# A decoder block on one core: memory projections moved into the cross attention's program, two score buffers for its first four tiles, and merges amid the weight splits of the mixing stage

## The diff under test

The memory stage is gone. Its work stands at the head of the cross attention's block and uses buffers that are free there: the memory rows lie in `xr`, their turned form in `q_t`, the key weights in `p_t`, the value weights in two buffers of the norm, and the sums in `acc` and `s_ps`. Turns of x stand between the parts of the projections; the splits of the weights stand between those of x. The first four tiles have a loop of their own, where the scores alternate between `s_ps` and `acc`, and `probs` is doubled. The loads of the norm's gain and shift go behind the weights. In the mixing stage four weight splits of VectorE instead of six stand before the first merge.

```diff
+    def cut_lo(self, eng, start=0, end=None):
...
                         dve.tensor_tensor(w_lo[:, k, :], held.raw[:, k, :], f32(w_hi[:, k, :]), ALU.subtract)\
                             .then_inc(w_ready, 1)
-                cut_weights(0, 6)
-                for t in range(2):
-                    merge_weights(t, 0, t, s)
-                    merge(t, t, s)
-                    rest(t, t)
-                    if t == 0:
-                        cut_weights(6, MIX // P)
+                cut_weights(0, 4)
+                merge_weights(0, 0, 0, s)
+                merge(0, 0, s)
+                cut_weights(4, 5)
+                rest(0, 0)
+                cut_weights(5, MIX // P)
+                merge_weights(1, 0, 1, s)
+                merge(1, 1, s)
+                rest(1, 1)
                 dve.wait_ge(norm.loaded, 32)
                 n = tile(0, 0, 0, s.n, first=True)
...
-                for k in range(MIX // P):
+                for k in range(5):
                     act.activation(w_hi[:, k, :], held.raw[:, k, :], ACT.Copy).then_inc(w_hi_ready, 1)
                 weights(0, 0)
+                for k in range(5, MIX // P):
+                    act.activation(w_hi[:, k, :], held.raw[:, k, :], ACT.Copy).then_inc(w_hi_ready, 1)
                 cut(0, 0)
                 weights(1, 1)
...
+def stage_cross(nc, ident, x_dram, mem, w_ck, w_cv, w_cq, w_co, ln_g, ln_b, *y_drams):
...
-        probs = st.sb("probs", [P, MH, MEM])
+        probs = st.sb("probs", [P, 2, MH, MEM])
         p_t = st.sb("p_t", [P, MH, mb, GRP])
+        k_mem, v_mem = st.sb("k_mem", [P, MH, MEM]), st.sb("v_mem", [P, mb, MW])
         o_hi, o_lo = st.sb("o_hi", [P, MH, GRP], F32R), st.sb("o_lo", [P, MH, GRP], F32R)
         top, nlow, tot, inv = (st.sb(n, [P, 2, MH]) for n in ("top", "nlow", "tot", "inv"))
         tp = st.ps("tp", [P, KC, P])
         s_ps = st.ps("s_ps", [P, MH, MEM])
         qd = st.ps("qd", [P, 2, GRP])
         acc = st.ps("acc", [P, D])
+        m_in = xr
+        m_t = q_t[:, :, :].rearrange("p h (a n) -> p (h a) n", n=MEM)
+        wk = p_t[:, :, :, :].rearrange("p h b n -> p (h b) n")
+        wv = [part[:, :, :].rearrange("p u (a n) -> p (u a) n", n=MW) for part in (norm.y, norm.out)]
+        m_ps = [acc[:, :].rearrange("p (k n) -> p k n", n=P),
+                s_ps[:, :, :].rearrange("p h (a n) -> p (h a) n", n=P)]
+        k_ps = acc[:, :].rearrange("p (h n) -> p h n", n=MEM)
+        v_ps = s_ps[:, :, :].rearrange("p (b a) m -> p b (a m)", b=mb)
+        score_ps = [s_ps[:, :, :], k_ps]
+        m_loaded, wk_loaded, wv_loaded = st.sem("m_loaded"), st.sem("wk_loaded"), st.sem("wv_loaded")
+        m_ready, m0_copied, m1_copied = st.sem("m_ready"), st.sem("m0_copied"), st.sem("m1_copied")
+        k_ready, v_ready, k_copied, v_copied = (st.sem(n) for n in ("k_ready", "v_ready", "k_copied", "v_copied"))
         a_loaded = [st.sem("a_loaded0"), st.sem("a_loaded1")]
...
-                norm.load(sp)
+                sp.dma_start(m_in[:, :, :], mem.rearrange("(b p) n -> p b n", p=P)).then_inc(m_loaded, 16)
...
-                for t in range(J):
-                    load_a(t, t // 2, t % 2)
-                sp_w.load(sp)
+                for t in range(2):
+                    load_a(t, 0, t)
+                for n, part in enumerate(wv):
+                    rows = w_cv[n * (KC // 2) * P:(n + 1) * (KC // 2) * P, :]
+                    sp.dma_start(part, rows.rearrange("(k p) n -> p k n", p=P)).then_inc(wv_loaded, 16)
+                sp_w.load(sp, 0, 3)
+                load_a(2, 1, 0)
+                sp_w.load(sp, 3, 6)
+                load_a(3, 1, 1)
+                sp_w.load(sp, 6)
...
+                def scores(j, out):
+                    for h in range(MH):
+                        ins = pe.matmul(out[:, h, :], q_t[:, h, j * P:(j + 1) * P], k_mem[:, h, :],
+                                        start=True, stop=True)
+                    ins.then_inc(s_ready, 1)
+                def turn(j):
+                    for h in range(MH):
+                        for b in range(mb):
+                            ins = pe.transpose(tp[:, 2 * h + b, :], probs[:, j % 2, h, b * P:(b + 1) * P], ident[:, :])
+                    ins.then_inc(pt_ready, 1)
+                def first_tiles():
+                    pe.wait_ge(q_copied, done(MH - 1))
+                    pe.wait_ge(k_copied, 1)
+                    pe.wait_ge(v_copied, 1)
+                    for j in range(2):
+                        scores(j, score_ps[j])
+                    for j in range(J):
+                        if j:
+                            pe.wait_ge(pt_copied, done(j - 1))
+                            transpose_x(j + J - 1, J // 2 + (j - 1) // 2, (j - 1) % 2)
+                            pe.wait_ge(ta_lo, done(j + J - 1))
+                        pe.wait_ge(p_ready, done(j))
+                        turn(j)
+                        if j + 2 < J:
+                            pe.wait_ge(e_ready, done(j))
+                            scores(j + 2, score_ps[j % 2])
...
+                def memory_keys(heads):
+                    for h in heads:
+                        for k in range(KC):
+                            ins = pe.matmul(k_ps[:, h, :], wk[:, k, h * P:(h + 1) * P], m_t[:, k, :],
+                                            start=k == 0, stop=k == KC - 1)
+                    return ins
+                def memory_values(b):
+                    for k in range(KC):
+                        ins = pe.matmul(v_ps[:, b, :], m_t[:, k, b * P:(b + 1) * P], wv[k // 4][:, k % 4, :],
+                                        start=k == 0, stop=k == KC - 1)
+                    return ins
+                pe.wait_ge(m_loaded, 16)
+                for b in range(mb):
+                    for k in range(KC):
+                        ins = pe.transpose(m_ps[b][:, k, :], m_in[:, b, k * P:(k + 1) * P], ident[:, :])
+                    ins.then_inc(m_ready, 1)
+                pe.wait_ge(m0_copied, 1)
+                pe.wait_ge(m1_copied, 1)
+                pe.wait_ge(wk_loaded, 16)
+                memory_keys((0, 1))
+                transpose_x(0, 0, 0)
+                memory_keys((2, 3)).then_inc(k_ready, 1)
+                pe.wait_ge(ta_lo, done(0))
+                transpose_x(1, 0, 1)
+                pe.wait_ge(wv_loaded, 32)
+                memory_values(0)
+                pe.wait_ge(ta_lo, done(1))
+                transpose_x(2, 1, 0)
+                memory_values(1).then_inc(v_ready, 1)
+                pe.wait_ge(ta_lo, done(2))
+                transpose_x(3, 1, 1)
                 queries(0)
+                first_tiles()
                 pe.wait_ge(sp_w.ready, co_cut)
                 groups(pe, tile, group)
...
+                def highest(t, u, scores):
+                    dve.wait_ge(s_ready, done(t))
+                    dve.wait_ge(e_ready, done(t - 2))
+                    dve.tensor_reduce(top[:, u, :], scores, AX.X, ALU.max).then_inc(top_ready, 1)
+                    dve.wait_ge(top_ready, done(t))
+                    dve.tensor_scalar(nlow[:, u, :], top[:, u, :], -scale, None, ALU.mult).then_inc(low_ready, 1)
+                def divide(t, u):
+                    dve.wait_ge(e_ready, done(t))
+                    s.then(dve.reciprocal(inv[:, u, :], tot[:, u, :]))
+                    dve.tensor_tensor(probs[:, u, :, :], probs[:, u, :, :],
+                                      inv[:, u, :].unsqueeze(2).to_broadcast([P, MH, MEM]), ALU.mult)\
+                        .then_inc(p_ready, 1)
+                def first_tiles():
+                    for j in range(2):
+                        highest(j, j, score_ps[j])
+                    for j in range(J):
+                        divide(j, j % 2)
+                        if j:
+                            cut_x(j + J - 1, (j - 1) * P)
+                        if j + 2 < J:
+                            highest(j + 2, j % 2, score_ps[j % 2])
...
-                for t in range(J):
+                dve.wait_ge(m_ready, 1)
+                dve.tensor_copy(m_t[:, :, 0:P], m_ps[0]).then_inc(m0_copied, 1)
+                cut_x(0, 0)
+                sp_w.cut_lo(dve, 0, 3)
+                dve.wait_ge(k_ready, 1)
+                dve.tensor_copy(k_mem[:, :, :], k_ps).then_inc(k_copied, 1)
+                for t in range(1, J):
                     cut_x(t, t * P)
-                sp_w.cut_lo(dve)
+                    sp_w.cut_lo(dve, 3 * t, 3 * t + 3)
+                first_tiles()
+                dve.wait_ge(norm.loaded, 32)
                 groups(dve, tile, group)
...
+                def exponentials(t, u, scores):
+                    act.wait_ge(low_ready, done(t))
+                    act.wait_ge(pt_ready, done(t - 2))
+                    act.wait_ge(p_ready, done(t - 2))
+                    for h in range(MH):
+                        ins = act.activation(probs[:, u, h, :], scores[:, h, :], ACT.Exp, scale=scale,
```

(83 more changed lines are left out.)

## The computation

```python
x = layer_norm(alpha * x + hybrid_mixer(x, ...), ln1_g, ln1_b)
x = layer_norm(alpha * x + memory_cross_attention(x, mem, w_cq, w_ck, w_cv, w_co), ln2_g, ln2_b)
x = layer_norm(alpha * x + moe_ffn(x, ...), ln3_g, ln3_b)

def memory_cross_attention(h, mem, w_cq, w_ck, w_cv, w_co):
    q = (h @ w_cq).reshape(B, T, 4, 128)
    k = (mem @ w_ck).reshape(B, M, 4, 128)
    v = (mem @ w_cv).reshape(B, M, 4, 128)
    p = softmax(einsum('bthd,bmhd->bhtm', q, k) * 128 ** -0.5)
    return einsum('bhtm,bmhd->bthd', p, v).reshape(B, T, 512) @ w_co
```

## Where the time went without the edit

| what | value |
|---|---|
| median of 3 runs | 3318.04 us (3315.39 to 3323.83) |
| the profiled execution's own time | 3320.08 us |
| its span | 3318.5 us |
| TensorE matmuls, busy | 2914.3 us, 88% |
| VectorE, busy | 1694.7 us, 51% |
| ScalarE, busy | 1397.5 us, 42% |
| mean granted clock of TensorE, share of full | 0.943 |
| mixing stage, first weight split to last store's issue | 755.20 to 974.91 us |
| memory stage, first transfer's issue to last copy | 980.65 to 1022.15 us |
| first tiles' scores of the cross attention, start | 1079.20 us |

### Profiler output for the unedited kernel

The page is one execution under the profiler, slowest core; times in us unless marked ns, Lnnn a source line. Parts: engine busy times, 40 slices in busy tenths (PEclk is TensorE's granted clock), DMA queues, the critical chain, the costliest instruction groups (busy, mean ns, idle before and its releaser), DMA issues. The chain is left out here.

```text
span 3318.5 us, 53687 instructions
## 1 busy us (share of the span) xinstructions
PE 2914.3 (88%) x14990; PEld 2416.1 (73%) x14991; DVE 1694.7 (51%) x3049; ACT 1397.5 (42%) x2164; POOL 1010.1 (30%) x1232
## 2 busy tenths in 40 slices
PE   7899979996977799567879999999999999999980
PEld 6777758985855577355758888888888778888860
DVE  3212247776741255467445555555566555555537
ACT  2112146673421255221035455555565555455532
POOL 1000000001220011247624444444444445444434
PEclk9999989998988899778979999999999999999995
DMA  3233364445643022432478878888898888888746
GB/s 126 86 121 128 138 244 171 163 144 168 205 157 118 32 90 88 162 96 83 102 256 245 237 227 259 233 249 239 251 274 256 251 245 244 230 257 230 227 99 217
DMA packets 200711, 609.66 MB, mean 184 GB/s; under 512 B 34793, under 2 KB 71146, under 8 KB 170914
## 3 DMA queue, kind: packets, MB, share of 16 engines
q1 hardware_dynamic: 134994, 378.88, 32.7%
q0 software_dynamic: 55312, 186.49, 23.5%
q10 hardware_dynamic: 10304, 42.99, 3.3%
HBM read 437.88 MB, written 170.39 MB: 183 GB/s over the span
## 5 line engine op out<-in xcount | busy, mean ns | idle before, releaser
L101 PE MATMUL exp_gu<-exp_gu_hi,exp_xt_hi 128*128 x1280 | 515.7, 403 | 7.0 <-DVE exp_gu_lo L2260 5.4
L103 PE MATMUL exp_gu<-exp_gu_hi,exp_xt_lo 128*128 x1280 | 502.4, 392 | 0.0
L102 PE MATMUL exp_gu<-exp_gu_lo,exp_xt_hi 128*128 x1280 | 500.2, 391 | 0.0
L2260 DVE TENSOR_TENSOR exp_gu_lo<-exp_raw_gu,exp_gu_hi (+1 forms) x128 | 293.5, 2294 | 164.6 <-ACT exp_gu_hi L2198 164.6
L2326 POOL TENSOR_TENSOR exp_gate_tile<-exp_gate_tile 128x1 f32<-128x1 f32 x160 | 85.5, 535 | 769.4 <-DMA acc<-exp_out,exp_put_rows 552.4
L2327 POOL DMA_INDIRECT acc<-exp_out,exp_put_rows x160 | 276.5, 1728 | 32.0 <-issue 23.3
L101 PEld LDWEIGHTS exp_gu<-exp_gu_hi,exp_xt_hi 128*128 128x128 f32 x1280 | 243.0, 190 | 52.5 <-issue 7.5
L103 PEld LDWEIGHTS exp_gu<-exp_gu_hi,exp_xt_lo 128*128 128x128 f32 x1280 | 241.3, 189 | 52.7
L101 PE MATMUL exp_y<-exp_dn_hi,exp_ht_hi 128*128 x640 | 265.5, 415 | 15.4 <-ACT exp_out L2222 12.1
L102 PEld LDWEIGHTS exp_gu<-exp_gu_lo,exp_xt_hi 128*128 128x128 f32 x1280 | 242.2, 189 | 45.5
L2270 DVE TENSOR_TENSOR exp_xt_lo<-exp_tp,exp_xt_hi 128x1024 fp32r<-128x1024 f32 x161 | 197.1, 1224 | 117.5 <-ACT exp_xt_hi L2209 117.1
(11 more groups left out here) (325 smaller groups left out, 6219.9 us busy)
## 6 DMA issues: line engine op xcount, KB each, us to landing
exp_raw_gu<-in_exp_gate SPq DMA_DIRECT2D x64, 1024.0 KB, 5.2
exp_raw_gu<-in_exp_up SPq DMA_DIRECT2D x64, 1024.0 KB, 8.3
exp_raw_dn<-in_exp_down SPq DMA_DIRECT2D x64, 1024.0 KB, 11.4
qt<-proj_out ACTq DMA_DIRECT2D x12, 1024.0 KB, 6.1
kt<-proj_out ACTq DMA_DIRECT2D x12, 1024.0 KB, 6.0
o<-attn_o_sb SPq DMA_DIRECT2D x48, 256.0 KB, 2.4
mix_o_in<-o SPq DMA_DIRECT2D x48, 256.0 KB, 5.5
shared_xa<-x SPq DMA_DIRECT2D x24, 512.0 KB, 4.7
```

The lines of the kernel that those rows point to most:

```text
L101: pe.matmul(out, a_hi, b_hi, start=first, stop=False)
L102: pe.matmul(out, a_hi, b_lo, start=False, stop=False)
L103: return pe.matmul(out, a_lo, b_hi, start=False, stop=last)
L2260: dve.tensor_tensor(by_chunk(gu_lo, s, part), raw_chunk(s, part), f32(by_chunk(gu_hi, s, part)), ALU.subtract).then_inc(gu_cut, 1)
```

## Measured

Change in run time: -0.78%.

The changed kernel took 3291.47 us (median of 4 runs, 3289.05 to 3296.6) against 3318.32 us for the kernel before (4 runs): 26.9 us less, ratio 0.9922 with a 95% interval of 0.9906 to 0.9937. The profiled executions have spans of 3288.0 and 3318.5 us.

The account below looks back on a forecast made before the run. TensorE's own order, with hand-offs to ScalarE and VectorE, was taken to bound the kernel. Gains of 16.6, 6.9, 4.7 and 1.0 less 1.5 us gave 27.7 us, so 3290.5 us, range 3283 to 3299.

Parts of the forecast that it names:

- Queries start 16.6 us earlier, less 1.5 us for late key weights: Head of the cross attention: projections overlap turns, so queries start 16.6 us earlier; nine loads posted together cost perhaps 1.5 us.
- Queries 6.9 us shorter, as the weight pieces are ready: Query products: four heads at 5.6 us each cost 22.4 us instead of 29.3 us if weight pieces are already split.
- First four tiles 4.7 us shorter, with turns 9.8 us apart twice and 7.5 us once: First four tiles, 10.3 us each before: two score buffers bring scores early, about 4.7 us less.
- Mixing about 1 us shorter: Mixing stage: one weight split fills the idle 1.84 us ahead of the first rest, about 1 us less.
- The way to a slower end, TensorE held by late weights: Key weights and weight pieces queue behind other loads, TensorE waits over 30 us, ending near 3325 us; chance of slower 0.02.

## Afterwards

### Why the prediction was right, and where its terms were not

The prediction was 3290.5 us, the kernel took 3291.47 us. The direction held, and so did the mechanism of the largest term. That the sum came within 1 us was luck: all four gains in it were off in size, by +6.1, -1.8, -3.1 and -0.6 us against the trace, and the errors nearly cancel (27.7 us foreseen, 28.3 us by the stretches, 26.9 us by the medians).

The main cause of the 26.9 us: at the head of the cross attention TensorE no longer stands still for loads and for the hand-offs to ScalarE and VectorE, because the memory projections fill that time. (The projections compute keys and values from the memory rows; a turn is the transposition of one tile, and its two cuts split it into a high part on ScalarE and a low part on VectorE.) From the block's first transfer to the first query it was 68.58 us before and 47.38 us after, and the queries themselves took 24.89 instead of 29.97 us. Putting only the four turns of x behind the projections lost 9.2 us again (3300.7 us); loading x and the query weights late as well, with all splits of x ahead of those of the weights, lost another 9.1 us (3309.82 us); 8.1 us are left to the kernel before, of which 4.15 us are the stage boundary with the two loads issued in it, and 2.7 us the first tiles (38.30 us there, 41.04 us before). The removed boundary is the smallest of the three shares at the stage's head. The shares hold for this order of undoing; no other was run.

- *Queries start 16.6 us earlier, less 1.5 us for late key weights.* (The terms given for it, projections of 30.4 us, four turns of 1.97 us and 2.4 us of cuts from 991.7 on, add up to 1032.4, not the 1032.6 stated.) They started 21.2 us earlier. This term was mis-sized twice. The nine transfers posted together delayed nothing that mattered: the key product started 10.84 us after the block's first transfer, against 11.09 us in the kernel before, so the 1.5 us were not there. And a turn of x was taken at the 1.97 us that it costs after an idle gap. Between products of a busy TensorE it costs 0.88 us of its time (1000.78 to 1001.66), which makes 3.3 us for three turns; the last turn and its cuts took 3.41 us instead of 4.37 us.
- *Queries 6.9 us shorter, as the weight pieces are ready.* 5.1 us. No query waited for a piece, as foreseen. But a piece had held the queries for 0.79 us only. The larger waits were a copy of a query head that ScalarE made late, behind weight splits that waited for their loads (2.54 us), and slow products after the wait ahead of the first query. Both waits, for the piece and for the copy, went; of the slow products about 1.6 us stayed, as TensorE waits 2.37 us for the last tile's low part ahead of the first query, and the next seven products came about 0.43 us apart instead of 0.23 us. So the first copy of a head came after 7.44 us, not 5.6 us.
- *First four tiles 4.7 us shorter, with turns 9.8 us apart twice and 7.5 us once.* 1.6 us, with 11.04, 10.87 and 7.43 us. The forecast does not add up by itself: the turns were 10.45, 10.32 and 10.29 us apart before, and 9.8 twice and 7.5 once are 4.0 us less, not 4.7. The reasoning on the order held: what spaces the turns is the next tile's scores, their maximum, their exponentials and only then the cut that frees the transposition buffer. What failed is the size of a step: a pitch of 9.8 us leaves about 2.4 us for the scores (11.04 less 9.8, taken off 3.62 us), as in the kernel before (2.50, 2.41 and 2.37 us), and they took 3.62 and 3.45 us at half the clock. With a single score buffer the stretch took 43.17 us, 3.7 us more; with 26 unused products in the gaps it took 32.64 us, 6.8 us less. These are single traces, and the two-buffer stretch ranged from 37.62 to 39.43 us over three of them, so both sizes are uncertain by some 2 us, but not in sign.
- *Mixing about 1 us shorter.* The first product of that stage came 1.15 us earlier (23.37 us after the first weight split before, 22.22 us after), but at the stage's end 0.4 us was left, 0.3 to 0.5 us in three of the four edited kernels, which have the same mixing stage, and 1.5 us in the fourth. This share is far below what the totals resolve, and no kernel with it alone was run.
- *The way to a slower end, TensorE held by late weights.* It did not happen: TensorE shows no idle time from the start of the key product to the last turn of x, and none for weight pieces in the queries.

The clock, on the rows: with the granted clock at 1.00, its level of 2.4 GHz, eight transposing instructions take 1.04 us; behind idle gaps of 2.4 to 5.3 us nearly all take 1.85 to 1.97 us, and where it is 1.97 us the granted clock shows 0.50, the level of 1.2 GHz. Two did not: one took 1.09 us behind 2.37 us, one 1.10 us behind 3.23 us. The Trainium skill, "TensorE: Matmul & The Clock Gate", section "Part 1: The HAM clock gate", says that the throttled state is the default and that activity releases it. By that rule work put into gaps can pay for itself, and the trace of the filled gaps agrees: 26 unused products, a granted clock of 1.00 instead of 0.66 and 6.8 us less. The same section says that the number of slow products at a start varies from run to run of one kernel. No kernel here has two traces, but kernels with the same code up to a point agree with it. The first 32 key instructions took 10.02 us in the changed kernel and 8.83 us in the one with a single score buffer, whose edit lies behind them. The same score products took 3.62 and 3.45 us in the changed kernel and 2.67 and 2.76 us in the one whose turns stood behind the projections, and the stretch 39.43 and 37.62 us. What decides between them is open; so the 2.1 us between the kernel before and the single-buffer kernel, which have the same order there, aren't laid to the change.

### What to carry to other kernels

Place independent products inside the waits of a load-and-cut chain on the same in-order engine: by the edits undone one after the other, a third of this gain was the order of TensorE's own program, a third the early loads, and less than a sixth the removed boundary. Price an instruction by the row that has the same neighbour, busy or idle, as the new place gives it: here that is 0.88 or 1.97 us for the same turn. Where a loop of hand-offs leaves TensorE idle for some 5 us per step, try unused products in the gaps: here they took 6.8 us off a stretch from which the second buffer had taken 1.6 to 5.6 us. No run has them with a single buffer.

### What was not expected of the hardware

Adding work made a stretch faster: 26 products, which took 2.75, 3.62, 3.62 and 2.88 us in their four gaps, shortened 39.43 us to 32.64 us. And nine transfers posted within about 11 us at the block's start, some 7 MB, left the first two as quick as when only those two were posted: 5.0 us for the memory rows in both kernels, and 10.3 us for the key weights against 10.2 us before. The later ones took longer: 13.3 and 15.4 us for the two halves of the value weights, 1 MB each.
